# Last block's projections down by tokens: held activations, 512 moving weight columns, 32 sample tokens in fp32 side by side

## Chip, core and metric

One core of one Trainium2 chip. The metric is the time of the program on the device in microseconds (us), lower is better. The kernel before takes 2151.7 us, the median of three runs (2151.05 to 2152.39).

## What is computed

One decoder layer on 256 prompt tokens and 32 sample tokens (8 sequences of 4), all in float32 with `D_MODEL` 2048 and `D_FF` 5632. The change touches the last of its three blocks:

```python
def swiglu(x, w_gate, w_up, w_down):
    return (jax.nn.silu(x @ w_gate) * (x @ w_up)) @ w_down
...
    x = x + FFN_RES * rmsnorm(swiglu(rmsnorm(x, p['g_ffn1_pre']), ...w_ffn1...), p['g_ffn1_post'])
    # mixer: one input projection, mLSTM heads and a depthwise convolution, one output projection
    x = x + rmsnorm(mix, p['g_mix_post'])
    x = x + FFN_RES * rmsnorm(swiglu(rmsnorm(x, p['g_ffn2_pre']), p['w_ffn2_gate'], p['w_ffn2_up'],
                                     p['w_ffn2_down']), p['g_ffn2_post'])
```

## The kernel before

Activations lie by features: 128 features on the partitions, 16 chunks of them (`XC`), all 288 tokens (`TOK`) along the row. Weights come from one stream of 512 KB pieces, each 8 blocks of 128x128 (`CH`), through four slots of `raw`. ScalarE copies a piece to `whi` in fp32r, a form that TensorE takes in one pass (`split_hi`, L1006); VectorE (even pieces) or GpSimd (odd ones) subtracts to get the rest, `wlo` (`split_lo`, L1465, L2033). Activations are split alike, `hh` and `hl` for the hidden layer. TensorE multiplies every block three times, high by high, high by low, low by high (`multiply`, L568 to L570): the weight block is held, the 288 tokens stream. The next piece's high half waits until the piece three before is multiplied, the load of a slot for its `wlo` (L489).

A feed-forward block runs in two halves of 24 and 20 chunks of 128 hidden features. In each half the gate and up tiles come first (`gate_up`: L1585 to L1608 on VectorE, L1105 and L1109 on ScalarE, L2056 on GpSimd), then 16 tiles of the projection down (`down`, `down_body`), 48 pieces in the first half and 40 in the second. Each such tile is one bank of PSUM, evicted by L1647 (first half) or added by L1649 (second).

At the end of the last block the squares are summed over features by matmuls with ones (`post_norm`, L660), a root and a reciprocal give one factor for each token, and transposes (L688) spread these over the partitions. VectorE multiplies and adds the residual for 11 chunks (`last_residual`, L1563, L1564), GpSimd for 5 (L2274, L2276), SyncE stores them (L526, L531). Beside it TensorE computes three prompt states (`prompt_memory`, L871) that ScalarE evicts (L1032) and stores. Two other places have matmuls with 32 held columns, in fp32 and four side by side in the array: `gate_parts` (L754) and `query_memory` (L805).

## Time and profile before

| what | us |
|---|---|
| median of three runs | 2151.7 |
| the profiled execution | 2148.78 |
| its span in the trace | 2147.1 |
| projections down of the last block, first half (48 pieces) | 152.32 |
| the same, second half (40 pieces) | 126.94 |
| from the last of these matmuls to the end | 14.52 |

Durations in a row are of single instructions; on TensorE they overlap, so what one matmul costs is read from where the next begins. A written fp32 matmul stands in the trace as two, each of two passes: the 16 of `gate_parts` are 32 there. A line of the kernel is written L568.

### The profile page before, as it was taken

Reading aid. Unit: us, or ns where it says so; the run is one execution under the profiler, and the core shown is the slowest. Engines: PE = TensorE matmul, PEld = TensorE weight load, DVE = VectorE, ACT = ScalarE, POOL = GpSimd, SP = SyncE. Lnnn points to the kernel's source line nnn. Section 1 sums busy time; section 2 is a strip of 40 time slices with the busy share of each in tenths; the row PEclk is TensorE's granted clock in tenths of the full one; section 3 lists DMA queues with packets and bytes.
Section 4 is the critical chain, followed back from the end, with each engine's and each line's share of the span. In section 5 each row is a group of like instructions: output and inputs, shape, how many; then the busy total and the mean of one; then the engine's idle time right before and its main releaser. Section 6 shows DMA issues by size and latency. Waiting matters only on the chain.

```text
span 2147.1 us, 41436 instructions
## 1 busy us (share of the span) xinstructions
PE 2138.1 (100%) x16212; PEld 2125.4 (99%) x16212; DVE 973.5 (45%) x1432; ACT 889.0 (41%) x1158; POOL 979.6 (46%) x585
## 2 busy tenths in 40 slices
PE   9999999999999999999999999999999999999998
PEld 9999999999999999999999999999999999999998
DVE  6533432223333324977768738533432223333323
ACT  6434333333333334644345446434333333333443
POOL 1444443434444445477757332444443434444444
PEclk9999999999999999999999999999999999999999
DMA  7454555545454544567766654554455555454543
GB/s 252 164 171 161 163 170 168 165 158 172 161 172 159 172 162 151 194 216 241 252 215 227 203 164 153 167 170 162 163 169 169 164 159 171 162 172 157 198 166 127
DMA packets 124986, 379.01 MB, mean 177 GB/s; under 512 B 28860, under 2 KB 36672, under 8 KB 123876
## 3 DMA queue, kind: packets, MB, share of 16 engines
q1 hardware_dynamic: 100320, 351.10, 49.3%
q10 hardware_dynamic: 24452, 26.64, 3.9%
q8 instruction: 62, 1.02, 0.2%
q14 instruction: 24, 0.20, 0.0%
q0 software_dynamic: 128, 0.07, 0.0%
HBM read 362.31 MB, written 15.44 MB: 176 GB/s over the span
## 4 chain that ended last, share of the span: by engine, by line
PE 98%; DVE 1%; ACT 0%; issue 0%; POOL 0%; POOLq 0%
PE bank L570 30%; PE bank L568 30%; PE bank L569 30%; PE bank L634 1%; PE bank L630 1%; PE bank L623 1%; PE bank L932 1%; PE bank L934 1%; PE bank L933 1%; PE bank L805 0%; DVE wlo L1465 0%; PE bank L641 0%; PE bank L787 0%; DVE x_res L1564 0%; DVE x_res L1547 0%; DVE bank L1544 0%
## 5 line engine op out<-in xcount | busy, mean ns | idle before, releaser
L2033 POOL TENSOR_TENSOR wlo<-raw,whi 128x1024 fp32r<-128x1024 f32 x331 | 795.9, 2407 | 809.8 <-ACT whi L1006 716.6
L568 PE MATMUL bank<-xh,whi 128*128 128x288 f32 x3344 | 992.4, 297 | 0.0
L569 PE MATMUL bank<-xl,whi 128*128 128x288 f32 x3344 | 989.0, 296 | 0.0
L570 PE MATMUL bank<-xh,wlo 128*128 128x288 f32 x3344 | 987.0, 295 | 0.0
L1006 ACT ACTIVATE whi<-raw 128x1024 fp32r<-128x1024 f32 x652 | 687.4, 1056 | 588.9 <-PE bank L570 552.5
L1465 DVE TENSOR_TENSOR wlo<-raw,whi 128x1024 fp32r<-128x1024 f32 x323 | 468.6, 1452 | 767.3 <-ACT whi L1006 765.9
L568 PEld LDWEIGHTS bank<-xh,whi 128*128 128x128 f32 x3344 | 631.0, 189 | 3.2 <-issue 2.2
L570 PEld LDWEIGHTS bank<-xh,wlo 128*128 128x128 f32 x3344 | 630.1, 188 | 0.0
L569 PEld LDWEIGHTS bank<-xl,whi 128*128 128x128 f32 x3344 | 629.5, 188 | 0.2
L570 PE MATMUL bank<-hh,wlo 128*128 128x288 f32 x1408 | 417.7, 297 | 0.0
L568 PE MATMUL bank<-hh,whi 128*128 128x288 f32 x1408 | 416.4, 296 | 0.0
L569 PE MATMUL bank<-hl,whi 128*128 128x288 f32 x1408 | 410.7, 292 | 0.0
L569 PEld LDWEIGHTS bank<-hl,whi 128*128 128x128 f32 x1408 | 268.7, 191 | 0.0
L568 PEld LDWEIGHTS bank<-hh,whi 128*128 128x128 f32 x1408 | 264.7, 188 | 0.0
L570 PEld LDWEIGHTS bank<-hh,wlo 128*128 128x128 f32 x1408 | 264.0, 188 | 0.0
L2056 POOL TENSOR_TENSOR scr<-scr 128x288 f32<-128x288 f32 x88 | 74.6, 848 | 207.9 <-ACT scr L1105 207.9
L1109 ACT ACTIVATE hh<-scr 128x288 f32 (+1 forms) x88 | 39.1, 444 | 276.1 <-DVE scr L1606 275.9
L1105 ACT ACTIVATE scr<-scr 128x288 f32<-128x288 f32 x88 | 39.2, 445 | 221.4 <-DVE scr L1585 221.4
L1585 DVE TENSOR_TENSOR scr<-bank,rstd 128x288 f32<-128x288 f32 x176 | 80.2, 456 | 77.0 <-PE bank L570 72.3
L1767 DVE SCALAR_TENSOR_TENSOR bank<-upad,vec,bank 128x256 f32<-128x256 f32 x232 | 92.7, 480 | 0.0
L2046 POOL TENSOR_TENSOR ssq<-ssq,sq 128x288 f32<-128x288 f32 x45 | 37.4, 831 | 79.6 <-ACT sq L1169 54.4
L1608 DVE TENSOR_TENSOR hl<-scr,hh 128x288 f32 (+1 forms) x88 | 40.3, 458 | 63.6 <-ACT hh L1109 63.6
(296 smaller groups left out, 1251.1 us busy)
## 6 DMA issues: line engine op xcount, KB each, us to landing
raw<-stream SPq DMA_DIRECT2D x654, 512.0 KB, 3.6
C<-c_in ACTq DMA_DIRECT2D x4, 2048.0 KB, 9.5
cs_out<-C ACTq DMA_DIRECT2D x4, 2048.0 KB, 8.0
y_out<-x_res SPq DMA_DIRECT2D x7, 288.0 KB, 3.0
bc<-row_copy ACTq DMA_DIRECT2D x4, 448.0 KB, 8.4
conv_out<-upad ACTq DMA_DIRECT2D x4, 302.0 KB, 4.7
upad<-conv_in ACTq DMA_DIRECT2D x4, 272.0 KB, 3.3
dec<-turned_d SPq DMA_DIRECT2D x16, 64.0 KB
```

Source lines behind the costliest of these rows:

```text
L568: pe.matmul(out, wh, mov_hi[:, k, :], start=first, stop=False)
L569: pe.matmul(out, wh, mov_lo[:, k, :], start=False, stop=False)
L570: return pe.matmul(out, wl, mov_hi[:, k, :], start=False, stop=last)
L1006: act.activation(whi[:, g % SLOTS, :], raw[:, g % SLOTS, :], ACT.Copy).then_inc(hi_ready, 1)
L1105: act.activation(scr[:, 2, :], scr[:, f % 2, :], ACT.Sigmoid).then_inc(sig_ready, 1)
L1109: act.activation(hh[:, k, :], scr[:, 4, :], ACT.Copy).then_inc(h_hi, 1)
L1465: dve.tensor_tensor(wlo[:, g % SLOTS, :], raw[:, g % SLOTS, :], whi[:, g % SLOTS, :].bitcast(F32), ALU.subtract).then_inc(lo_ready[g % SLO ...
L1585: ins = dve.tensor_tensor(out, src, rstd[:, :], ALU.mult)
L1608: dve.tensor_tensor(hl[:, k, :], scr[:, 4, :], hh[:, k, :].bitcast(F32), ALU.subtract)\
L1767: ins = dve.scalar_tensor_tensor(out=out, in0=up_prompt(j, SEQ, k), scalar=w, in1=acc, op0=ALU.mult, op1=ALU.add)
L2033: pool.tensor_tensor(wlo[:, g % SLOTS, :], raw[:, g % SLOTS, :], whi[:, g % SLOTS, :].bitcast(F32), ALU.subtract).then_inc(lo_ready[g % SL ...
L2056: pool.tensor_tensor(scr[:, 5 + f % 2, :], scr[:, f % 2, :], scr[:, 2, :], ALU.mult)\
```

## The change

In the last block alone, the projections down hold 128 tokens of `hh` or `hl` and stream 512 columns of weights. A piece becomes 8 output blocks of one hidden chunk, so it is multiplied by 2 token blocks x 2 column blocks x 3 terms = 12 matmuls of 512 columns. Output features are done in two groups of 1024 (`G`), so that the four blocks of a group lie in four banks. The 32 sample tokens go apart, in plain fp32 from `raw`: for each pair of pieces four matmuls with 32 held columns, at four places of the array (`few_rows`), into bank 0. So a slot's load also waits for `part_done`.

The residual is turned to tokens: VectorE transposes the 16 chunks between passes of the first half's gate loop, ScalarE stores them to `turned_x` and loads them back in twelve transfers of 32-float runs. Both gains and the squares are by tokens; the norm's factor is then a scalar of the partition. VectorE finishes all nine output blocks, GpSimd applies the gain to four of them before the end. `conv_stored` and `v_stored` are renamed. The diff, cut:

```diff
+WIDE = 512
+DOWN_BANKS = (((4, 5), (6, 7)), ((1, 2), (3, 4)))
+FEW_BANK = 0
...
+            def pieces_after_few(half):
+                for g in range(DOWN_FROM[half] + SLOTS, min(DOWN_FROM[half] + DOWN_PIECES[half] + SLOTS, PIECES)):
+                    sp.wait_ge(lo_ready[g % SLOTS], g // SLOTS)
+                    sp.wait_ge(part_done, PAIRS_TO[half] + (g - SLOTS - DOWN_FROM[half]) // 2 + 1)
+                    sp.dma_start(raw[:, g % SLOTS, :], stream[g]).then_inc(landed[g % SLOTS], 16)
+            pieces(mixer_to, DOWN_FROM[0] // SLOTS + 1)
+            pieces_after_few(0)
+            pieces((DOWN_FROM[0] + DOWN_PIECES[0]) // SLOTS + 1, DOWN_FROM[1] // SLOTS + 1)
+            pieces_after_few(1)
+            down_t = FFN2_T + FFN_TILES - XC
+            for G in range(2):
+                sp.wait_ge(tile_evicted, down_t + (1 if G == 0 else 6))
+                a, b = (P // 2, 0) if G == 0 else (0, P // 2)
+                sp.dma_start(moved[b:b + P // 2, :], few[a:a + P // 2, G, :]).then_inc(tail_landed, 16)
...
+            sp.wait_ge(y_new, 7)
+            for q in range(Q_GROUP):
+                sp.dma_start(y_out[SEQ:TOK, q * WIDE:(q + 1) * WIDE], xt[NS * q:NS * (q + 1), few_at])\
+                    .then_inc(out_stored, 16)
+            store_block(8, 0, 1, 0)
+            store_block(9, 0, 1, 1)
+            sp.wait_ge(out_stored, 16 * (8 + Q_GROUP))
...
+            def down_by_tokens(g, T, n, h_from, half):
+                def rows(G, k, a, b):
+                    s = (g + G * n + k) % SLOTS
+                    out = bank[DOWN_BANKS[G][a][b]][:, :]
+                    high, low = hh[:, k, a * P:(a + 1) * P], hl[:, k, a * P:(a + 1) * P]
+                    wh, wl = whi[:, s, b * WIDE:(b + 1) * WIDE], wlo[:, s, b * WIDE:(b + 1) * WIDE]
+                    pe.matmul(out, high, wh, start=k == 0, stop=False)
+                    pe.matmul(out, low, wh, start=False, stop=False)
+                    return pe.matmul(out, high, wl, start=False, stop=k == n - 1)
+                def few_rows(G, k):
+                    pe.wait_ge(h_ready, h_from + k + 2)
+                    if k == 0:
+                        pe.wait_ge(tile_evicted, T + 1 if G else T - 3)
+                    for r in range(2):
+                        piece = g + G * n + k + r
+                        pe.wait_ge(landed[piece % SLOTS], 16 * (piece // SLOTS + 1))
+                    for r in range(2):
+                        for b in range(2):
+                            m = NS * (2 * r + b)
+                            s = (g + G * n + k + r) % SLOTS
+                            last = pe.matmul(bank[FEW_BANK][m:m + NS, :], h_few[:, k + r, :],
+                                             raw[:, s, b * WIDE:(b + 1) * WIDE], start=k == 0, stop=k == n - 2,
+                                             skip_group_check=True, tile_position=(0, m))
+                    last.then_inc(part_done, 1)
+                pairs = [(G, k) for G in range(2) for k in range(0, n, 2)]
+                few_rows(0, 0)
+                for m, (G, k) in enumerate(pairs):
+                    if G == 0 and k % CH == 0:
+                        pe.wait_ge(h_ready, h_from + min(n, k + CH))
+                    piece_start(g + G * n + k, 0, None)
+                    if half == 1 and m == len(pairs) - 1:
+                        piece_start(g + G * n + k + 1, 0, None)
+                        for r in range(2):
+                            for b in range(2):
+                                last = rows(G, k + r, 0, b)
+                        last.then_inc(part_done, 1)
+                        for r in range(2):
+                            last = rows(G, k + r, 1, 0)
+                        last.then_inc(part_done, 1)
+                        for r in range(2):
+                            rows(G, k + r, 1, 1).then_inc(piece_done, 1)
+                        continue
+                    for r in range(2):
+                        if r:
+                            piece_start(g + G * n + k + 1, 0, None)
+                        for a, b in TOKEN_BLOCKS:
+                            if G == 1 and k + r == 0 and (a, b) == (1, 1):
+                                pe.wait_ge(tile_evicted, T + 2)
+                            last = rows(G, k + r, a, b)
+                        last.then_inc(piece_done, 1)
+                    if m + 1 < len(pairs):
+                        few_rows(*pairs[m + 1])
...
-            post_norm(2, (4, 5))
-            for h in range(1, H):
-                prompt_memory(h)
+            pe.wait_ge(tile_evicted, FFN2_T + FFN_TILES - XC + 6)
+            prompt_memory(1)
+            pe.wait_ge(sq_ready, 2 * XC + 9)
+            pe.matmul(bank[0][:, 0:1], same_token, stat[:, 8:9], start=True, stop=True).then_inc(norm_row, 1)
+            prompt_memory(2)
+            prompt_memory(3)
...
+            def load_turned(m):
+                if m == 0:
+                    act.wait_ge(turned_stored, 64 * H + 16 * XC)
+                if m < 8:
+                    src = turned_x[:, :, :, NS * m:NS * (m + 1)].rearrange("c q t f -> t (c q) f")
+                    dst = xt[NS * (m % 4):NS * (m % 4 + 1), m // 4 * D_MODEL:(m // 4 + 1) * D_MODEL]
...
+                act.dma_start(dst.rearrange("t (m f) -> t m f", f=NS), src).then_inc(tail_landed, 16)
...
+            def down_by_tokens(g, T, n, half):
+                if half == 1:
+                    load_table(5, ACT.Sqrt)
+                    act.dma_start(gains, gain_row[0:1, :].broadcast_to([P, D_MODEL])).then_inc(tail_landed, 16)
+                    for q in range(Q_GROUP):
...
+                for p in range(2 * n):
+                    split_hi(g + p + LOOK)
+                    if half == 0 and p % 3 == 1 and p // 3 < 12:
+                        load_turned(p // 3)
+                    if half == 1 and p == n + 2:
+                        for m, (a, b) in enumerate(TOKEN_BLOCKS):
+                            square_block(T, m + 2, yt[:, block_at(a, 0, b)], 4 * a + b, m)
+                if half == 1:
...
+                    act.wait_ge(norm_sum, 6)
+                    block_root(0, stat[:, 9:10])
+                    square_block(T, 9, yt[:, block_at(1, 1, 0)], 6, 6)
+                    square_block(T, 10, yt[:, block_at(1, 1, 1)], 7, 7)
+                    square_block(T, 11, few_sum, 8, 8)
+                    act.wait_ge(norm_sum, 7)
+                    block_root(1, stat[:, 10:11])
...
+                            act.activation(h_few[:, k, :], scr[:, 4, SEQ:TOK], ACT.Copy)
...
-            post_root(5, 4.0)
-            act.wait_ge(norm_row, 6)
-            act.activation(rpost[:, :], bank[5][:, 0:TOK], ACT.Copy).then_inc(rpost_ready, 1)
-            for h in range(1, H):
-                store_memory(h)
+            store_memory(1)
+            act.wait_ge(norm_row, 5)
+            block_root(2, bank[0][:, 0:1])
+            store_memory(2)
+            store_memory(3)
...
+                for G in range(2):
+                    for p in range(n):
+                        if p == n - 1:
+                            dve.wait_ge(part_done, PAIRS_TO[half] + (G + 1) * n // 2)
+                            evict_few(G, 1 if half or G == 0 else XC - 8)
+                        split_lo(g + G * n + p + LOOK)
+                    if half == 1 and G == 1:
+                        continue
+                    dve.wait_ge(piece_done, g + (G + 1) * n)
+                    for m, (a, b) in enumerate(TOKEN_BLOCKS):
+                        evict(a, G, b, 1 if half or G == 0 or m < 3 else 0)
+                if half == 0:
+                    return
+                dve.wait_ge(part_done, PAIRS_TO[2] + 1)
+                evict(0, 1, 0, 1)
+                evict(0, 1, 1, 1)
+                dve.wait_ge(part_done, PAIRS_TO[2] + 2)
+                evict(1, 1, 0, 1)
+                dve.wait_ge(sq_ready, 2 * XC + 6)
+                dve.tensor_reduce(stat[:, 9:10], stat[:, 0:4], AX_X, ALU.add).then_inc(norm_sum, 1)
+                dve.wait_ge(tail_landed, TURNED_IN + 16 * (1 + Q_GROUP + 2))
+                dve.tensor_tensor(few_sum[0:P // 2, :], few[0:P // 2, 0, :], moved[0:P // 2, :], ALU.add)
+                dve.wait_ge(norm_sd, 6)
+                dve.reciprocal(nfac[:, 0:1], nsd[:, 0:1]).then_inc(norm_fac, 1)
+                dve.wait_ge(piece_done, PIECES)
+                evict(1, 1, 1, 1)
+                dve.tensor_tensor(few_sum[P // 2:P, :], few[P // 2:P, 1, :], moved[P // 2:P, :], ALU.add)\
+                   .then_inc(tile_evicted, 1)
+                def finish(dst, src, fac):
+                    dve.scalar_tensor_tensor(out=dst, in0=src, scalar=fac, in1=dst, op0=ALU.mult, op1=ALU.add)\
+                       .then_inc(y_new, 1)
+                def gain_and_finish(dst, src, fac, gain_part):
+                    link(dve.scalar_tensor_tensor(out=src, in0=src, scalar=fac, in1=gain_part, op0=ALU.mult, op1=ALU.mult))
+                    dve.tensor_tensor(dst, src, dst, ALU.add).then_inc(y_new, 1)
+                def finish_block(a, G, b):
+                    at_block = block_at(a, G, b)
+                    if G == 0:
+                        finish(xt[:, at_block], yt[:, at_block], nfac[:, a:a + 1])
+                    else:
+                        gain_and_finish(xt[:, at_block], yt[:, at_block], nfac[:, a:a + 1], gains[:, block_at(0, G, b)])
+                dve.wait_ge(norm_fac, 3)
+                dve.wait_ge(y_scaled, 4)
+                finish_block(0, 0, 0)
+                dve.wait_ge(sq_ready, 2 * XC + 8)
+                dve.tensor_reduce(stat[:, 10:11], stat[:, 4:8], AX_X, ALU.add).then_inc(norm_sum, 1)
+                finish_block(0, 0, 1)
+                dve.wait_ge(norm_sd, 7)
+                link(dve.reciprocal(nfac[:, 1:2], nsd[:, 1:2]))
+                finish_block(1, 0, 0)
+                finish_block(1, 0, 1)
+                finish_block(1, 1, 0)
+                finish_block(1, 1, 1)
+                dve.wait_ge(norm_sd, 8)
+                link(dve.reciprocal(nfac[:, 2:3], nsd[:, 2:3]))
+                dve.wait_ge(tile_evicted, T + 11)
+                gain_and_finish(xt[:, few_at], few_sum, nfac[:, 2:3], few_gains)
+                finish_block(0, 1, 0)
+                finish_block(0, 1, 1)
...
+                    if norm_at == 4 and half == 0:
+                        for m in range(5):
+                            gates_up(2 + 2 * m, 4 + 2 * m)
+                            for c in range(4 * m, 4 * m + 4 if m < 4 else 0):
+                                dve.transpose(out=y[:, c, :], in_=x[:, c, :]).then_inc(turned, 1)
+                    else:
+                        gates_up(2 - 2 * half, n // 2)
...
+                    if stage == 2:
+                        for p in range(2 * n):
+                            split_lo(g + p + LOOK)
+                            if half == 1 and p == n + 8:
+                                pool.wait_ge(tail_landed, TURNED_IN + 16 * (1 + Q_GROUP))
+                                for m, (a, b) in enumerate(TOKEN_BLOCKS):
+                                    pool.wait_ge(sq_ready, 2 * XC + m + 1)
+                                    block = yt[:, block_at(a, 0, b)]
+                                    pool.tensor_tensor(block, block, gains[:, block_at(0, 0, b)], ALU.mult)\
+                                        .then_inc(y_scaled, 1)
...
+            down_order = [(CH * G + t, f0 + k) for G in range(2) for k in range(n) for t in range(CH)]
```

VectorE's `evict` is `tensor_copy` in the first half and `tensor_tensor` add in the second, on 128x512; ScalarE's `square_block` is one square with a running sum on 128x512; `block_root` is one root.

## Rows read from the trace of the kernel before

**Rows 1.** The page, part 1: busy time, share and instructions.

```profile
PE 2138.1 (100%) x16212; PEld 2125.4 (99%) x16212; DVE 973.5 (45%) x1432; ACT 889.0 (41%) x1158; POOL 979.6 (46%) x585
```

**Rows 2.** The page, part 4: the chain that ended last, by engine.

```profile
PE 98%; DVE 1%; ACT 0%; issue 0%; POOL 0%; POOLq 0%
```

**Rows 3.** Stretches in us: down first half, down second half, the end.

```profile
core 0: us, PE busy (x) PEld busy (x) DVE busy (x) ACT busy (x) POOL busy (x), PEclk, DMA share, GB/s
...
1599.44:1751.76 152.32, 152.32 (x1155) 152.32 (x1154) 38.36 (x43) 51.37 (x49) 57.44 (x24) 1.00 0.52 168
...
2005.64:2132.58 126.94, 126.94 (x963) 126.94 (x962) 34.33 (x36) 52.60 (x70) 57.86 (x34) 1.00 0.47 156
2132.58:2147.10 14.52, 7.77 (x46) 6.61 (x44) 8.23 (x13) 3.33 (x8) 7.12 (x6) 0.88 0.59 218
```

**Rows 4.** Groups by line, 1599.44 to 1751.76: count, busy us, mean ns, idle before.

```profile
L2033 POOL TENSOR_TENSOR wlo<-raw,whi 128x1024 fp32r<-128x1024 f32 x24 | 57.4, 2394 | 93.8 <-ACT whi L1006 93.8
L1006 ACT ACTIVATE whi<-raw 128x1024 fp32r<-128x1024 f32 x48 | 51.0, 1062 | 97.7 <-PE bank L570 97.7
L1465 DVE TENSOR_TENSOR wlo<-raw,whi 128x1024 fp32r<-128x1024 f32 x24 | 30.1, 1255 | 72.7 <-ACT whi L1006 72.5
```

**Rows 5.** Timeline of TensorE at the end: start us, us, instructions.

```profile
2132.44 0.29 PE L570 MATMUL bank<-hh,wlo 128*128 128x288 f32 x1
...
2135.24 5.35 PE L871 MATMUL bank<-late_kv 128*128 128x256 f32 x24
```

**Rows 6.** Timeline of TensorE around `query_memory` of the first head.

```profile
939.55 0.29 PE L570 MATMUL bank<-xh,wlo 128*128 128x288 f32 x1
939.77 1.93 PE L805 MATMUL bank<-C,qw 128*32 128x256 f32 x32
941.63 0.40 PE L568 MATMUL bank<-xh,whi 128*128 128x288 f32 x1
941.87 0.29 PE L569 MATMUL bank<-xl,whi 128*128 128x288 f32 x1
```

**Rows 7.** The same timeline around `gate_parts`.

```profile
880.41 2.15 PE L754 MATMUL bank<-x_res,gwt 128*32 128x288 f32 x32
882.49 0.40 PE L568 MATMUL bank<-xh,whi 128*128 128x288 f32 x1
```

**Rows 8.** The same, asked from 881.6 on: the last sixteen of them.

```profile
881.41 1.15 PE L754 MATMUL bank<-x_res,gwt 128*32 128x288 f32 x16
```

**Rows 9.** Timeline of VectorE at the end.

```profile
2135.11 0.76 DVE L1563 TENSOR_TENSOR bank<-y,bank 128x576 f32<-128x576 f32 x1 [0.64 <-PE bank L688]
2135.91 0.76 DVE L1564 TENSOR_TENSOR x_res<-bank,x_res 128x576 f32<-128x576 f32 x1
2136.59 0.75 DVE L1563 TENSOR_TENSOR bank<-y,bank 128x576 f32<-128x576 f32 x1
...
2142.92 0.46 DVE L1564 TENSOR_TENSOR x_res<-bank,x_res 128x288 f32<-128x288 f32 x1
```

**Rows 10.** Timeline of the engines' queues at the end: SyncE's last store.

```profile
2143.74 0.70 SPq L526 DMA_DIRECT2D y_out<-x_res  x1
```

**Rows 11.** Timeline of ScalarE at the end: the first square of the norm.

```profile
2132.78 0.28 ACT L1146 ACTIVATE sq<-bank 128x128 f32<-128x128 f32 x1 [3.47 <-PE bank L570]
```

**Rows 12.** Groups by line, whole span: a VectorE form, an eviction by ScalarE, a transpose.

```profile
L1908 DVE SCALAR_TENSOR_TENSOR C<-C,bc,bank 128x512 f32<-128x512 f32 x32 | 21.8, 742 | 13.1 <-PE bank L857 13.1
L1032 ACT ACTIVATE late_c<-bank 128x512 f32<-128x512 f32 x4 | 2.4, 591 | 3.6 <-PE bank L871 3.6
L1840 DVE STREAM_TRANSPOSE qkvo<-scr 128x256 f32<-128x256 f32 x8 | 3.0, 417 | 0.0
```

**Rows 13.** Waits in sum, 1331 to 1599.4 (the first half's gate and up tiles).

```profile
DVE wlo L1465 <- ACT whi L1006: 110.8, 41, 3.8
```

**Rows 14.** DMA issues by line: KB each, median us from issue to landing.

```profile
raw<-stream SPq DMA_DIRECT2D x654, 512.0 KB, 3.6
...
late_kv<-turned_k ACTq DMA_DIRECT2D x1, 768.0 KB, 8.8
```

More of the change, by code:

```diff
@@ L75 @@
 PIECES = FFN2_P + FFN_PIECES
+DOWN_FROM = [FFN2_P + sum(UP_PIECES[:half + 1]) + sum(DOWN_PIECES[:half]) for half in range(2)]
+PAIRS_TO = [0, FF_HALVES[0], sum(FF_HALVES)]
 GAINS = ("g_ffn1_pre", "g_ffn1_post", "g_mix_pre", "g_mix_post", "g_ffn2_pre", "g_ffn2_post")
@@ L2299, in _ffn_pieces @@
         parts.append(_pieces(gu, _order(tiles, FIRST if f0 == 0 else 0)))
-        parts.append(_pieces(down, [(t, f0 + k) for t in range(XC) for k in range(n)]))
+        down_order = [(t, f0 + k) for t in range(XC) for k in range(n)]
+        if by_tokens:
+            down_order = [(CH * G + t, f0 + k) for G in range(2) for k in range(n) for t in range(CH)]
+        parts.append(_pieces(down, down_order))
         f0 += n
```

209 lines of the change are left out of this document (131 added, 78 removed).

## Prediction

> **What bounds the kernel now.** I read the page first, then the stretches of the last block, then the timeline of TensorE, since the change is one of matmul shapes. TensorE is busy for the whole span [rows 1], and the chain that ended last is TensorE's for 98% [rows 2]. In the two stretches that are rewritten it never stops: 152.32 us for 1152 matmuls and 126.94 us for 960 (the windows count a few neighbours), so 132.2 ns each and 279.3 us in all, at a granted clock of 1.00, which is 2.4 GHz [rows 3]. The others wait for it: each weight copy, and through it each subtraction, in sum 97.7, 93.8 and 72.7 us of one stretch [rows 4]. So the price of the change is TensorE's new time in these stretches, plus what happens to the 14.52 us behind them [rows 3], where TensorE no longer leads.
>
> **A 512-column matmul.** Streaming 288 columns at 2.4 GHz takes 120.0 ns, and a matmul costs 132.2, so 12.2 ns come on top. What they belong to no row shows. If they come once for each matmul or weight load, one of 512 columns costs 213.3 + 12.2 = 225.5 ns. If they go with the columns, 132.2 x 512 / 288 = 235.0. If they only show because a load of 128 weights is not quite hidden behind 120 ns, a stream of 213.3 hides it; then the nearest row is the fp32 matmul, where 24 of 2 x 256 columns lie 5.35 us long, 216 ns apart (23 gaps, the last one some 0.38 long), 2.7 above streaming [rows 5], and it costs 216.0. I take 225.5: fp32 matmuls stream each column over two clocks and show no 12 ns, so it is something that a full-rate stream meets, and the load of the weights, which is 128 columns in both shapes, is the other reader beside it. This is a choice, and both ends stay for the range. There are 88 pieces x 12 = 1056: 238.2 us (228.1 to 248.2).
>
> The Trainium skill, in TensorE: Matmul & The Clock Gate, section Back-to-back issue gap, gives N/2.4 + 2.5 ns. The fp32 rows agree (216); the full-rate ones don't (132.2 where it says 122.5). By it 1056 matmuls would be 227.9 us, which is nearly the low end; it is rival (b) below.
>
> **The sample tokens.** 44 visits (12 + 12 + 10 + 10 pairs) of four fp32 matmuls with 32 held columns. The kernel has this shape twice. `query_memory` is four such rounds, in the trace 32 instructions in 8 sets of four. From the last ordinary matmul before to the second behind it are 941.87 - 939.55 = 2.32 us [rows 6]; two ordinary ones (0.26) off leaves 2.056. `gate_parts` has 288 columns in place of 256 and takes 882.49 - 880.41 = 2.08 against 941.63 - 939.77 = 1.86 [rows 6, 7]: 27.5 ns more for each set and 32 columns, so a set of four costs two clocks for each column, and the four do run side by side. Eight sets of 256 columns at 213.3 + 2.7 are 1.728, which leaves 0.328 us for a visit: entering, draining, and reloading full weights. That it belongs to the visit and not to the sets shows in `gate_parts`: its first four sets took 881.41 - 880.41 = 1.00 us for 0.96 of streaming [rows 7, 8]. A new visit is two sets of 512 columns: 2 x (426.7 + 2.7) = 0.859, plus 0.328 = 1.187 us. Were all of the 2.056 spread over the sets (257 each, 43.7 above streaming), it would be 0.941. I take 1.187, which is 52.2 us for 44 (41.4 at the other end).
>
> The Trainium skill says in TensorEngine Tiling (Array Packing), Key Properties, that a change of tiling mode drains TensorE. The 0.328 us agree, and the rule speaks against this change: it pays the drain 88 times, in and out, where one visit for more pairs would pay it less often.
>
> **Sum of the two stretches.** 238.2 + 52.2 = 290.4 us against 279.3: +11.1. The columns alone explain it: a piece streamed 24 x 288 = 6912 and now 12 x 512 = 6144 and its half of a visit's 2048, 7168. Twelve fewer fixed costs for each piece save 0.146 us, the switch costs 0.164.
>
> **What must stay covered.** The high copy of piece p+3 starts with piece p, takes 1.06 us, the subtraction 1.26 or 2.39 [rows 4]; pieces of 12 x 0.2255 = 2.7 us and a visit for two still leave more than 8 us for 3.5. The load of a slot now waits also for `part_done`, behind which nothing but later loads is queued on SyncE: it is issued 1.2 us into pair j, lands 3.6 us later [rows 14], and TensorE wants it at pair j+2, 13.2 us in; even at the 8.8 us of the slowest big transfer [rows 14] there is room. The twelve reloads of x in 128-byte runs go by ScalarE's queue; the row with such runs, 768 KB in 8.8 us [rows 14], is three times one of them. If they did delay a load beyond that room, each pair would wait. On VectorE the wait for `part_done` at a group's end holds back one eviction of bank 0 and a subtraction; TensorE needs bank 0 only 5.4 us later. The four evictions of a group take 4 x 0.61 = 2.4 us in a stretch where VectorE idles 72.7 us over 24 subtractions [rows 4]. Sixteen transposes, four at a time, are 4 x 0.45 = 1.8 us (417 ns for 256 columns [rows 12]), and a subtraction of that stage waits 110.8/41 = 2.7 us on the mean [rows 13]; TensorE has three pieces in hand there. `h_few` adds a copy of 32 columns on ScalarE. GpSimd's four products of 512 columns come once. All at nothing; the price if a cover fails is a few us.
>
> **The end.** Before, the last matmul begins at 2132.44 [rows 5], VectorE ends at 2143.38 [rows 9], 10.94 later, and 3.7 us go to the last store, issued at 2143.74 [rows 10]. After: a bank is readable 0.34 us after the last matmul begins [rows 11], with 512 columns 0.43. At 576 columns a VectorE instruction that needs the one before starts 0.80 behind it, another 0.68 [rows 9]; 1.04 ns for each column (0.76 against 0.46) makes 0.73 and 0.61 at 512, and the form with a scalar some 0.05 more (742 ns [rows 12]). The list behind the last piece: eviction 0.61, half of the sample sum 0.61, four blocks with one instruction 2.64, three tiny ones 0.6, five blocks with two instructions 5 x 1.39 = 6.95: 11.4. VectorE comes about 0.3 late, as it still has an addition and a reciprocal from before. So it ends 12.1 us after the last matmul's start, 1.2 later than before. ScalarE's squares (591 ns for an eviction of that size [rows 12]) lie beside it, GpSimd no longer helps at the end, and norm matmuls and transposes leave the path. The last store has 256 KB in place of 144; I keep 3.7. So +1.2, with -1 to +3.
>
> **Total.** 2148.8 (profiled) + 11.1 + 1.2 = 2161.1. The median of the runs is 2.9 above the profiled one, so 2164.0.
>
> **Rivals.** (a) The 12.2 ns go with the columns: +10.0, 2174. For it: the fp32 matmul at half rate lacks them. Against it: nothing in the trace, since all full-rate streams have 288. (b) They are the weight load's, and hidden: -10.1, 2154, no change that can be measured. For it: 120 ns is the shortest stream here that must hide a load. (c) Faster: longer streams cover all that is fixed, the 12.2 ns and the entering and leaving of a visit, 216.0 and 0.941: -20.9, 2143. The point from which it turns: 1056 a + 44 b must be under 278.1 us, so with b = 1.187 a would have to be 213.8 ns, which is pure streaming; with b = 0.941, 224.2. Against it the drain in both tiled groups, which doesn't shrink with columns. Cheap visits alone: 2153. (d) The four don't run side by side, the change doesn't do what it says: 8 x 0.429 + 0.328 = 3.76 us a visit, +113, 2277; the slope of 27.5 ns speaks against it [rows 6, 7]. (e) TensorE waits for a slot or a bank: with 1 us for each pair +44, 2208.
>
> **Chances.** Forecast (2158 to 2170) 0.46; (a) 0.22; (b) 0.16; (c) 0.06; cheap visits alone 0.04; (d) 0.02; (e) or another wait 0.04. A measurement tells about 0.2%, 4.3 us, from no change. Under 2147.4 lies (c): 0.06. From there to 2156.0 (b) and cheap visits, with a little of the forecast: 0.22. Above: 0.72. The range 2149 to 2177 takes in the forecast, (a), (b) and cheap visits, and leaves out (c), (d), (e), some 0.12.
>
> **What would show it.** In the profile after: the distance of two 512-column matmuls (225, 235 or 216 ns) and the length of the two stretches (290 us); from the last full matmul before a visit to the second after it 1.19 us beyond two ordinary ones; no idle time of TensorE but these; VectorE's last instruction 12.1 us after the last matmul's start. I am wrong if the distance is under 224 ns together with visits under 1 us, or if TensorE waits for `whi`, `wlo` or `raw`.

## The result, and the profile after

The changed kernel takes 2172.1 us at the median of four runs (2171.1 to 2173.1), the kernel before, run beside it, 2151.4 (2150.5 to 2152.4): ratio 1.0099, 95% interval 1.0087 to 1.0112, 20.7 us slower. The forecast was 2164.0 with 2149 to 2177: the direction and the range held, and one term, the 512-column matmuls, was 8.5 us too small.

The profiled run took 2173.0 us (span 2171.3; before 2148.8 and 2147.1). Its three stretches, in the columns of [rows 3]:

```profile
core 0: us, PE busy (x) PEld busy (x) DVE busy (x) ACT busy (x) POOL busy (x), PEclk, DMA share, GB/s
1603.61:1766.80 163.19, 163.19 (x770) 110.39 (x769) 33.79 (x33) 51.28 (x50) 57.55 (x24) 1.00 0.53 171
2020.66:2156.62 135.96, 135.96 (x642) 92.01 (x641) 33.33 (x34) 45.41 (x54) 53.40 (x23) 1.00 0.45 163
2156.62:2171.30 14.68, 5.83 (x27) 4.50 (x25) 11.71 (x21) 4.50 (x12) 0.00 (x0) 0.91 0.60 214
```

Against [rows 3] the first half of the last projection down is 10.9 us longer, the second 9.0, the end 0.2: +20.1 us, which is the 20.7 of the medians but for 0.6. TensorE is still busy from end to end in both stretches at a granted clock of 1.00, which is 2.4 GHz, so these 20 us are work, not waiting. What the work costs shows in TensorE's timeline around one visit (start us, duration, the instruction; the eight matmuls of a visit stand in one row):

```profile
1609.94 0.40 PE L757 MATMUL bank<-whi,hl 128*128 128x512 f32 x1
1610.17 0.40 PE L758 MATMUL bank<-wlo,hh 128*128 128x512 f32 x1
1610.50 1.06 PE L771 MATMUL bank<-raw,h_few 128*32 128x512 f32 x8
1611.49 0.50 PE L756 MATMUL bank<-whi,hh 128*128 128x512 f32 x1
1611.83 0.40 PE L757 MATMUL bank<-whi,hl 128*128 128x512 f32 x1
1612.07 0.40 PE L758 MATMUL bank<-wlo,hh 128*128 128x512 f32 x1
1612.30 0.39 PE L756 MATMUL bank<-whi,hh 128*128 128x512 f32 x1
1612.53 0.39 PE L757 MATMUL bank<-whi,hl 128*128 128x512 f32 x1
```

Two neighbours lie 0.23 us apart (1611.83, 1612.07, 1612.30, 1612.53); over both stretches the distance is 234 ns at the median and 233.6 on the mean of those that touch no visit, where 288 columns had 132.2. From the last ordinary matmul ahead of the visit to the second behind it are 1611.83 - 1610.17 = 1.66 us (1.661 at the median of all visits); two ordinary distances off leaves 1.194. So 1056 x 0.2336 = 246.7 us and 44 x 1.194 = 52.5: 299.2, which is the length of the two stretches, against 279.3. (What was expected of the experiments below was written with 233.9 for the distance.)

The end, on VectorE (the first and the last of its rows, and SyncE's last store), which answers to [rows 9, 10]:

```profile
2157.09 0.67 DVE L1729 TENSOR_TENSOR y<-bank,y 128x512 f32<-128x512 f32 x1
...
2158.50 0.75 DVE L1780 SCALAR_TENSOR_TENSOR x_res<-y,nfac,x_res 128x512 f32<-128x512 f32 x1
...
2167.17 0.74 DVE L1784 SCALAR_TENSOR_TENSOR y<-y,nfac,spare 128x512 f32<-128x512 f32 x1
2167.95 0.69 DVE L1785 TENSOR_TENSOR x_res<-y,x_res 128x512 f32<-128x512 f32 x1
```

```profile
2167.70 1.32 SPq L570 DMA_DIRECT2D y_out<-x_res  x2
```

VectorE ends at 2168.64, 12.25 us after the last matmul of the stretch began (2156.39), and the span 2.7 us later.

One thing in this profile is no part of the change. All that TensorE waited for in the whole span (us in total, times, longest):

```profile
PE bank L683 <- POOL ident L2377: 2.0, 1, 2.0
PE bank L959 <- DVE ml L2197: 1.9, 1, 1.9
PE bank L1095 <- ACT scr L1216: 0.9, 1, 0.9
```

The second of them is in the mixer, in code that did not change, and was not in the profile of before; it comes and goes (three of the four experiments on the kernel before show it, at 1.8 and 1.9 us). With the lower clock behind it (0.57 from 1202 to 1206, where the kernel before has 1.00) and 0.5 us at the start, this execution is 3.9 us behind by 1335. That fits the difference between the 24.2 us of the two profiled runs and the 20.7 of the medians. The rows of the last block are later by it, not longer.

The weights did come under pressure, without reaching TensorE. The waits of ScalarE in the second half (2020.66 to 2156.62); before, the idle time ahead of the high copies ended with TensorE [rows 4]:

```profile
ACT whi L1109 <- DMA raw<-stream: 54.1, 18, 8.0
ACT whi L1109 <- PE bank L758: 22.0, 15, 1.6
```

A slot of `raw` is now given back only behind a visit, so each load is issued later and the copy meets it in flight: SyncE waited for visits 42 times in the two stretches, 252 us in all. The longest wait, 8.0 us, ends at 2037.5, after the two loads of `late_kv` and the five of the gains were issued (2022.3 to 2026.0). Of DMA issues by line (KB each, median us from issue to landing) those are:

```profile
late_kv<-turned_v ACTq DMA_DIRECT2D x1, 768.0 KB, 6.6
late_kv<-turned_k ACTq DMA_DIRECT2D x1, 768.0 KB, 9.8
...
spare<-gain_row ACTq DMA_DIRECT2D x4, 64.0 KB, 11.4
```

The pieces in hand covered it here.

### The profile page after: what moved, and what is told of

It is laid out like the page before. It is cut to its first block, busy times and chain, and to the rows that moved or that the text cites. A ratio compares the mean times of both kernels' runs of the same rounds, so it can differ in the third digit from the quotient of the medians.

```text
span 2171.3 us, 39770 instructions
## 1 busy us (share of the span) xinstructions
PE 2158.3 (99%) x15490; PEld 2048.2 (94%) x15490; DVE 1008.7 (46%) x1447; ACT 885.1 (41%) x1188; POOL 967.3 (45%) x567
## 4 chain that ended last, share of the span: by engine, by line
PE 97%; DVE 2%; ACT 0%; issue 0%; POOL 0%; DVEq 0%; POOLq 0%; ACTq 0%
PE bank L610 25%; PE bank L612 25%; PE bank L611 25%; PE bank L756 4%; PE bank L758 4%; PE bank L757 4%; PE bank L771 2%; PE bank L676 1%; PE bank L672 1%; PE bank L665 1%; PE bank L1032 1%; PE bank L1034 1%; PE bank L1033 1%; DVE wlo L1633 1%; PE bank L683 0%
## 5 line engine op out<-in xcount | busy, mean ns | idle before, releaser
L612 PE MATMUL bank<-hh,wlo 128*128 128x288 f32 x704 | 208.7, 296 | 0.0
L610 PE MATMUL bank<-hh,whi 128*128 128x288 f32 x704 | 208.0, 296 | 0.0
L611 PE MATMUL bank<-hl,whi 128*128 128x288 f32 x704 | 205.2, 292 | 0.0
L756 PE MATMUL bank<-whi,hh 128*128 128x512 f32 x352 | 143.7, 408 | 0.0
L758 PE MATMUL bank<-wlo,hh 128*128 128x512 f32 x352 | 139.5, 396 | 0.0
L757 PE MATMUL bank<-whi,hl 128*128 128x512 f32 x352 | 139.0, 395 | 0.0
L611 PEld LDWEIGHTS bank<-hl,whi 128*128 128x128 f32 x704 | 134.2, 191 | 0.0
L610 PEld LDWEIGHTS bank<-hh,whi 128*128 128x128 f32 x704 | 132.2, 188 | 0.0
L612 PEld LDWEIGHTS bank<-hh,wlo 128*128 128x128 f32 x704 | 131.9, 187 | 0.0
L756 PEld LDWEIGHTS bank<-whi,hh 128*128 128x128 f32 x352 | 66.0, 187 | 50.7 <-issue 36.9
```

The source lines that it names most:

```text
L610: pe.matmul(out, wh, mov_hi[:, k, :], start=first, stop=False)
L611: pe.matmul(out, wh, mov_lo[:, k, :], start=False, stop=False)
L612: return pe.matmul(out, wl, mov_hi[:, k, :], start=False, stop=last)
L756: pe.matmul(out, high, wh, start=k == 0, stop=False)
L757: pe.matmul(out, low, wh, start=False, stop=False)
L758: return pe.matmul(out, high, wl, start=False, stop=k == n - 1)
```

## Experiments

My theory after this profile: everything beyond the forecast is the streamed column, 0.454 ns each in place of 0.417 and a constant; the visits are as worked out. (With 233.6 ns the line through the two lengths is 0.452 ns for each column and 1.9 ns for each matmul; these are used below, and the expectations have 0.454 and 1.4.) The rivals: a constant for each load of weights that grew for another reason (the load no longer hides, the values, the memory's other readers), or visits that aren't what they seem.

Totals are read against the kernel before that ran beside them: 2149.3 us for experiments 1 to 4 and 6 to 9, 2150.7 for 5 and 10, 2149.7 for 11 and 12. The changed kernel was 20.7 us above its own. Experiments 1 to 3 and 6 to 9 are one run each, the others 4 to 10.

**1. Most of the visits left out.** In `few_rows`, on top of the changed kernel; a long matmul gives the signal (`part_done`) of a visit that is gone:

```diff
                         for b in range(2):
+                            if k not in (0, n - 2):
+                                continue
...
```

> Leaves out the sample tokens' matmuls of 36 of the 44 visits (the first and the last of each group stay), so the sample tokens' output is not the reference's. Theory: a visit costs 1.19 us wherever it stands and nothing waits behind it, so 36 x 1.19 = 42.9 us go and the two stretches take 299.2 - 42.9 = 256.3 us; the matmuls of 512 columns stay 234 ns apart. Rival, contention (the extra nanoseconds come from what the visits read or leave queued): the distance falls toward 225.5 ns and about 9 us more go. Rival, a cover fails (pieces of 2.81 us are too short for the splits): less than 35 us go and TensorE waits for whi or wlo.

2126.9 us, 22.4 under the kernel before and so 43.1 less than the changed one, for 36 visits (42.9 were expected). The first half:

```profile
1599.37:1738.70 139.33, 139.33 (x612) 108.75 (x610) 34.28 (x33) 51.43 (x50) 57.76 (x24) 1.00 0.62 202
```

20 visits fewer there took 163.2 - 139.3 = 23.9 us, 1.19 for each, as the timeline said. The distance of the others stayed 234 ns, so a visit does not slow its neighbours. In the second half TensorE stood twice, ahead of 2011 and 2014.4, for 0.3 us each, by its waits for `wlo` and for `raw<-stream`: without visits there was less slack.

**2. One of the four side by side.** Only the first of four matmuls of each set is issued:

```diff
                         for b in range(2):
+                            if k and (r, b) != (0, 0):
+                                continue
...
```

> In each visit but the first of a group only one of the four sample matmuls is left, so the sample tokens' output is not the reference's. Theory: the four run side by side and a visit is paid for its sets and its entering and leaving; three fewer beside each other save only the steps of some 7 ns, at most 0.04 us a visit: 40 visits fall by 0 to 2 us in all. Rival, the four share a stream's bandwidth: a visit falls by up to three quarters of 0.86 us, 0.64 us, which is 26 us in all.

2168.0 us. The visit, now of two matmuls:

```profile
1619.52 0.40 PE L758 MATMUL bank<-wlo,hh 128*128 128x512 f32 x1
1619.85 1.05 PE L773 MATMUL bank<-raw,h_few 128*32 128x512 f32 x2
1620.82 0.50 PE L756 MATMUL bank<-whi,hh 128*128 128x512 f32 x1
1621.16 0.40 PE L757 MATMUL bank<-whi,hl 128*128 128x512 f32 x1
```

Three quarters of the sample work gone, and it is 1.64 us from 1619.52 to 1621.16, against 1.66; over 40 visits that is under 1 us, where the rival had 26. The four do run side by side; what costs is the stream of 2 x 512 columns over two clocks each and the way in and out.

**3. Each stream of 512 as two of 256**, with the weights named again for each:

```diff
-                    pe.matmul(out, high, wh, start=k == 0, stop=False)
...
+                    for c, (held, moving) in enumerate(((high, wh), (low, wh), (high, wl))):
+                        for q in range(2):
+                            part = slice(q * WIDE // 2, (q + 1) * WIDE // 2)
+                            last = pe.matmul(out[:, part], held, moving[:, part], ...
```

> Each matmul of 512 columns is issued as two of 256 with the same held block, twice as many weight loads for the same columns. Theory, the extra goes with the columns: 132.2 ns at 288 and 233.9 at 512 lie on 1.4 ns + 0.454 ns a column, so one of 256 costs 117.6, a pair 235.3, and the two stretches grow by 1056 x 1.4 = 1.5 us. Rival, the extra is per weight load or per matmul of this shape (20.6 ns above streaming): 106.7 + 20.6 = 127.3, a pair 254.6, and the stretches grow by 21.9 us.

2171.9 us, the first half:

```profile
1600.25:1764.67 164.42, 164.42 (x1346) 141.11 (x1345) 34.41 (x33) 51.42 (x50) 57.51 (x24) 1.00 0.53 171
```

Twice the instructions for the same columns, and 1.2 us more in 163. A half costs 117.7 ns, a pair 235.4. A constant of 12 ns for each instruction would have added some 7 us to this stretch (576 more of them). So the cost follows the columns: the line through 288 (132.2) and 512 (233.6), 0.452 ns for each column and 1.9 ns for an instruction, gives 117.7 at 256.

**4. One visit for four pieces** in place of two, which pays the way in and out half as often:

```diff
-                    pe.wait_ge(h_ready, h_from + k + 2)
+                    if k % 4:
+                        return
+                    pe.wait_ge(h_ready, h_from + k + 4)
...
```

> One visit for four pieces in place of two: the same sample matmuls, 22 visits of four sets in place of 44 of two. Theory, 0.33 us of a visit are entering, draining and reloading: 22 x 0.33 = 7.3 us go, from 2172 to about 2165, still slower than before (2151.4), and the visit is 2.05 us. Rival, the fixed part belongs to the sets: nothing changes. Rival, a new wait: a visit now needs all four slots of raw landed, and their next loads are issued only behind it, so TensorE waits at the next visit and the gain is given back.

2167.7 us (2165.9 to 2168.6), ratio to the kernel before 1.0084 (1.0067 to 1.0101). The first half fell to 159.1 us, 4.1 for 12 visits fewer: 0.34 each, near the 0.328 read from [rows 6]. The second half did not follow: 138.7 us in place of some 132.6. Four stretches of its start, one of them again in part, and all that TensorE waited for from 1600 on:

```profile
2000.00:2018.00 18.00, 18.00 (x130) 15.90 (x129) 6.93 (x11) 7.08 (x11) 5.60 (x3) 1.00 0.33 108
2018.00:2028.00 10.00, 8.67 (x38) 6.64 (x36) 1.72 (x2) 4.24 (x4) 4.74 (x2) 1.00 1.04 408
2028.00:2033.00 5.00, 2.68 (x16) 0.68 (x16) 1.11 (x1) 1.06 (x1) 1.69 (x2) 0.58 0.38 112
2033.00:2040.00 7.00, 7.00 (x31) 4.97 (x24) 1.10 (x1) 1.06 (x1) 0.69 (x1) 0.82 0.65 223
...
2030.10:2033.00 2.90, 2.68 (x16) 0.68 (x16) 0.00 (x0) 1.06 (x1) 1.66 (x1) 0.50 0.03 11
```

```profile
PE bank L773 <- DMA raw<-stream: 3.6, 1, 3.6
PE bank L1097 <- ACT scr L1218: 0.9, 1, 0.9
```

Between 2018 and 2028 the DMA engines are full (share 1.04, 408 GB/s, where the stretch before has 0.33 and 108), and a block of weights comes 3.6 us late. TensorE stands from 2026.7 to 2030.3. The granted clock is 0.50 behind it, its lower level (1.2 GHz); the stretches of 0.58 and 0.82 are mixtures of the two levels, and the first of them begins within the stop. So work at less than full speed follows the wait: of the 6.1 us that the second half is too long, 3.6 are the wait. What fewer visits save, fewer visits also take from the room that hides a load: a slot is held for four pieces.

**5. The same, with the gains' transfers later** (behind the 10th piece and more in place of ahead of the first):

```diff
+                    if half == 1 and p == 9:
+                        act.dma_start(gains, gain_row[0:1, :].broadcast_to([P, D_MODEL])).then_inc(tail_landed, 16)
...
```

> As quads (sample tokens multiplied once per four pieces, 12 visits fewer), and the five transfers that spread the last norm's gains over the partitions are issued later in the second half (after its 10th, 14th, 15th, 18th and 19th piece) instead of ahead of its first. In quads TensorE waited 3.6 us at 2026.3 for a block of weights, and its clock was down for some 5 us behind that. Theory (the broadcasts beside the 1.5 MB load of the late keys and values hold up the weights): the wait and the lower clock go, the second half takes 136.0 - 10 x 0.33 = about 132.7 us instead of 138.4, and the total is about 2163 to 2165, from 2167.7; still above the kernel before. Rival (the 1.5 MB load alone does it): the wait stays above 2 us and the total at 2166 to 2169.

2164.6 us (2163.7 to 2168.4), ratio 1.0060 (1.0044 to 1.0075). The total is the first theory's, but the profiled run, at 2168.4 the longest of the four, shows the rival's wait and a second one:

```profile
2029.98 3.33 PE L773 MATMUL bank<-raw,h_few 128*32 128x512 f32 x16 [2.21 <-DMA raw<-stream]
...
2059.33 1.92 PE L773 MATMUL bank<-raw,h_few 128*32 128x512 f32 x16 [1.14 <-DMA raw<-stream]
```

So the gains are a part of the collision and not all of it; the loads of `late_kv` make a wait too, and with a slot held for four pieces a single late block is enough. How often it happens in runs without a profile stays open. Either way the kernel before is faster by 14 us.

**6. The kernel before, with 256 of its 288 columns streamed** in the last projections down (chunks but the first and last):

```diff
-                pe.matmul(out, wh, mov_hi[:, k, :], start=first, stop=False)
+                pe.matmul(out, wh, mov_hi[:, k, 0:cols], start=first, stop=False)
...
```

> The kernel before, whose last projections down stream 256 columns (the prompt) in place of 288 for all but the first and last hidden chunk of each run, so the sample tokens' output is not the reference's. It prices the sample tokens where they are cheapest: as 32 more columns behind held weights. Theory, 1.4 ns + 0.454 ns a column: 1920 matmuls fall from 132.2 to 117.6 ns, 28 us go and the two stretches take 251 us. Then the prompt costs the same in both layouts (2112 x 117.6 = 248.4 us against 1056 x 233.9 = 247.0) and the whole loss is that of the sample tokens, 30.9 us here and 52.5 us as visits. Rival, a load of 128 weights is not hidden behind so short a stream: the distance stays near 132 ns and less than 5 us go.

2124.1 us; the stretches take 137.8 and 115.0 us, 118.5 ns for a 256-column matmul: 26.4 us less than before. That is what the 32 sample tokens cost as extra columns in most chunks, some 29 in all; as visits they cost 52.5. The prompt's tokens cost nearly the same either way: 2112 x 118.5 = 250 us before, 1056 x 233.6 = 247 after. The whole loss is the sample tokens.

**7. 32 held columns instead of 128** in the long matmuls:

```diff
+                    if 0 < k < n - 1:
+                        out, high, low = out[0:NS, :], high[:, 0:NS], low[:, 0:NS]
```

> The 512-column matmuls hold 32 columns in place of 128 for all but the first and last hidden chunk of a run, so most of the output is not the reference's; a weight load is a quarter as long. Theory, the stream itself takes 0.454 ns a column: they stay 234 ns apart. Rival, the weight load that lies beside a stream slows it: the 20.6 ns above streaming fall to about a quarter, the distance to 219 ns and the two stretches by some 14 us.

2163.5 us. With a quarter of the weights to load, the distance is 232 ns, where the rival had 219:

```profile
1605.73 0.39 PE L760 MATMUL bank<-wlo,hh 128*32 128x512 f32 x1
1606.05 1.06 PE L773 MATMUL bank<-raw,h_few 128*32 128x512 f32 x8
1607.05 0.41 PE L758 MATMUL bank<-whi,hh 128*32 128x512 f32 x1
1607.30 0.40 PE L759 MATMUL bank<-whi,hl 128*32 128x512 f32 x1
1607.54 0.39 PE L760 MATMUL bank<-wlo,hh 128*32 128x512 f32 x1
```

A part of the visit shrinks with the held block, and I take it for the reload: from the first matmul behind a visit to the next are 0.26 us here and 0.34 in the changed kernel. The load is not what makes a stream of 512 columns longer than 213 ns, but for 2 ns.

**8. Two-byte operands** in the long matmuls, on data of no meaning:

```diff
+                    few_bytes = ssq[:, :].bitcast(mybir.dt.bfloat16)
+                    high = low = few_bytes[:, 2 * TOK - P:2 * TOK]
+                    wh = wl = few_bytes[:, 0:WIDE]
...
```

> The 512-column matmuls take both operands as bf16 from one small tile (two hidden chunks' first values) in place of fp32r from the weights' slots; the copies and their waits stay, the output is not the reference's. It tells whether the 0.454 ns a column are those of four-byte values at full rate. Theory, they are: 512 columns of two bytes cost 213.3 + 2 to 3 = 216 ns, the two stretches fall by 1056 x 18 = 19 us. Rival, any full-rate stream has them (the clock that is granted, the writing of sums): it stays 234 ns.

2146.9 us, and the distances are 216:

```profile
1609.71 0.38 PE L759 MATMUL bank<-ssq 128*128 128x512 bf16 x1
1609.93 0.38 PE L760 MATMUL bank<-ssq 128*128 128x512 bf16 x1
1610.14 0.38 PE L761 MATMUL bank<-ssq 128*128 128x512 bf16 x1
1610.36 0.38 PE L759 MATMUL bank<-ssq 128*128 128x512 bf16 x1
```

The same shape with the same held columns goes at 216 ns, 0.422 for a column, at the same granted clock. But the edit changed two things together: the type of the operands, and the place they are read from, one small tile in place of the slots of weights and `hh`. Experiment 11 shows that places matter too. So four-byte operands are the likely source of the rest, and it isn't shown that they are the only one.

**9. All weights of the last block zero**, the schedule as it was:

```diff
-                act.activation(whi[:, g % SLOTS, :], raw[:, g % SLOTS, :], ACT.Copy).then_inc(hi_ready, 1)
+                act.activation(whi[:, g % SLOTS, :], raw[:, g % SLOTS, :], ACT.Copy, scale=0.0 if g >= FFN2_P else 1.0)\
...
```

> In the last block all weight parts are zero (a factor 0 in the copy, a piece less itself in the subtraction), so that the hidden values and the sums are zero as well; the same instructions, the last block's output is not the reference's. It tells whether the 0.454 ns a column come from what the numbers are. Theory, they don't: 132.2 ns at 288 columns and 234 at 512 stay. Rival, the array is slowed by its load without the granted clock showing it: 122.5 and 216 ns, the last block 70 us shorter.

2169.4 us with distances of 132.2 and 234 ns: the values don't matter here.

**10. The low-order products with two-byte operands**, in the kernel before. Experiment 8 suggested a version that would beat both. Beside the products, it unrolls loops of the last block, adds two-byte buffers and moves `wlo`:

```diff
+                if two_byte(g):
+                    pe.matmul(out, whi[:, g % SLOTS, j * P:(j + 1) * P], hh[:, k, :], start=first, stop=False)
+                    pe.matmul(out, both[:, PIECE + j * P:PIECE + (j + 1) * P], hl16[:, k, 0:TOK],
...
+                    return pe.matmul(out, both[:, j * P:(j + 1) * P], hb[:, k, :], start=False, stop=last)
```

> The kernel before (weights held, 288 columns streamed), with one thing changed in the last block's two projections down: of the three products, high x high stays in four bytes; low activations x high weights and high activations x low weights have two-byte (bf16) operands on both sides. ScalarE makes one more copy of each block of weights (two-byte, some 1.06 us in 3.17 us of TensorE). Theory (what a 512-column stream of four-byte operands takes beyond 216 ns goes with four-byte operands, and with columns): 1408 of 2112 matmuls fall from 132.2 ns to 288 x 0.422 = 121.5, the stretches from 279.3 to about 264, the total by 15 us to about 2134 to 2136, under both kernels. Rival (each change between four-byte and two-byte operands costs TensorE time of its own, or a load of weights of two bytes does not hide as well): the distance stays at 132 ns or rises, the total is 2149 or more. Second rival (ScalarE's added copies come late): TensorE waits for whi appear in the stretches, and the gain is under 8 us.

2167.5 us (2164.9 to 2168.8), 17 slower than before, ratio 1.0070 (1.0056 to 1.0083). The rewritten stretches were shorter, but by 3.7 us in place of 15, with no wait of TensorE in them, so the second rival is out; the time was lost in stages that nobody had edited, where the distance of 288-column matmuls rose from 132.2 to 133.3 or 134.4 ns outside the mixer. The code of TensorE was the same in those stages, but their buffers lay at other addresses, since I had moved `wlo`.

**11. The kernel before, with `wlo` moved and nothing else:**

```diff
-        wlo = sb("wlo", [P, SLOTS, PIECE], F32R)
...
+        wlo = place("wlo", [P, SLOTS, PIECE], F32R)
         sq_at = arena[0]
```

> The kernel before with one thing changed: the four buffers of low-order weights (wlo, 16 KB in each partition) are allocated behind the vectors instead of beside whi, so that they and what lay behind them have other addresses in SBUF; not one instruction is added or taken away. In low_bf16 the distance between 288-column matmuls rose from 132.2 to 133.3-134.7 ns in stages whose code was not changed, and wlo had been moved in the same way. Theory (the addresses do it): distances of 133 to 135 ns over the whole kernel, the total 2163 to 2171. Rival (something else in low_bf16, such as its two-byte buffers or the longer program): distances of 132.2 and a total within 3 us of the kernel before.

2177.6 us (2177.5 to 2178.0) beside 2149.7, ratio 1.0128 (1.0111 to 1.0145): 28 us lost by two lines that allocate. The two halves of the last projection down, against 152.32 and 126.94 [rows 3]:

```profile
1619.68:1774.70 155.02, 155.02 (x1156) 155.02 (x1155) 38.31 (x43) 51.33 (x49) 57.30 (x24) 1.00 0.51 165
2032.66:2161.70 129.04, 129.04 (x962) 129.04 (x961) 33.98 (x36) 52.61 (x70) 57.67 (x34) 1.00 0.46 154
```

134.4 ns for each matmul at a granted clock of 1.00 and with the same instructions. Outside the mixer every stage has either this distance or 133.3 ns, which makes 11.2 us up to the mixer and 11.1 behind it. The mixer is 7 us longer, and holds the stop of 1.8 us named above. So the addresses matter. They don't settle the size alone. The same 100 us of the last block's gate and up tiles, in the kernel before, here and in experiment 10 (whose buffers of this stage lie as here), hold 759, 752 and 746 matmuls:

```profile
1420.00:1520.00 100.00, 100.00 (x759) 100.00 (x758) 39.74 (x48) 38.59 (x47) 43.31 (x24) 1.00 0.50 165
1420.00:1520.00 100.00, 100.00 (x752) 100.00 (x751) 39.11 (x48) 38.33 (x47) 42.82 (x24) 1.00 0.50 166
1420.00:1520.00 100.00, 100.00 (x746) 100.00 (x745) 40.09 (x47) 40.06 (x55) 42.56 (x24) 1.00 0.51 165
```

In experiment 10 the distance is 133.3 ns up to 1372, where TensorE waits 0.6 us for `wlo`, and 134.4 behind it. With `wlo` at its old place all runs have 132.2 in this stage, behind such a wait too (0.8 us in experiment 12). What decides between the two higher distances stays open; which of the buffers, and which bits of an address, wasn't tried.

**12. Experiment 10 with `wlo` back in its place:**

```diff
-        wlo16 = place("wlo16", [P, SLOTS, 2 * PIECE], BF16, arena[0])
-        wlo = place("wlo", [P, SLOTS, PIECE], F32R)
+        wlo = sb("wlo", [P, SLOTS, PIECE], F32R)
...
+        wlo16 = place("wlo16", [P, SLOTS, 2 * PIECE], BF16, WLO_AT)
```

> low_bf16 with wlo back at its old address (its two-byte view lies on the same bytes); all else as in low_bf16. There three matmuls of the last projections down took 390 ns together, against 396.6 in the kernel before, and the two stretches 150.3 and 125.3 us against 152.3 and 126.9. Theory (the addresses cost low_bf16 its 2.2 ns in every matmul elsewhere): the other stages are back at 132.2 ns, the stretches take 276 us or less, and the total is 2142 to 2147, under both kernels. Rival (the higher distances come with the two-byte operands or the longer program): the other stages stay at 134 ns, the total at 2164 to 2168.

2147.8 us (2146.8 to 2151.4) beside 2149.7, ratio 0.9991 (0.9981 to 1.0001). The other stages are back at 132.2 ns, so the penalty of experiment 10 was the addresses. The stretches:

```profile
1600.46:1751.66 151.20, 151.20 (x1156) 117.45 (x1155) 38.03 (x44) 93.97 (x95) 56.97 (x24) 1.00 0.52 170
2005.49:2131.35 125.86, 125.86 (x963) 97.73 (x961) 33.15 (x37) 86.78 (x108) 56.74 (x34) 1.00 0.48 159
```

277.1 us against 279.3, and 2 us less in all, with an interval that still touches no change; both are just outside what I had expected (276 us or less, and 2142 to 2147). Two of three products with two-byte operands took 1.1 ns off the mean of three, not two thirds of 10.7. So 0.422 ns for a column, seen where every matmul is of two bytes and 512 columns, does not hold for mixed streams of 288. Whether the changes of type, the shorter stream or the places that are read take it back stays open.

## Why the prediction was right and where it failed

**A 512-column matmul: this step failed.** It took the 12.2 ns beyond pure streaming as a constant for each matmul, 225.5 ns, and so 238.2 us for 1056. They measured 233.6 ns and 246.7 us, 8.5 more, which is the whole error of the stretches but 0.3. Rival (a), per column, was right, within 1.4 ns of its 235.0: the total, 2172.1, lies outside the forecast's own 2158 to 2170 and near (a)'s 2174. The reason that I gave for the constant, the load of the weights beside the stream, is refuted by experiments 3 (twice the loads, 1.2 us in 163) and 7 (a quarter of the load, 1.6 ns less); the fp32 rows of 216 ns that spoke for it are two clocks for a column, and so were no row for a full-rate stream of four bytes. The trace of before had nothing to decide with, all its full-rate streams being 288 long, so that 0.22 for (a), half of the forecast's chance, was too little. By the Trainium skill's N/2.4 + 2.5 ns, its gap of an isolated matmul (TensorE: Matmul & The Clock Gate, Back-to-back issue gap), the distance would be 215.8: the two-byte streams of experiment 8 agree (216), the four-byte ones don't (233.6). Rival (b), which came to nearly that figure, is out.

**The visits: right.** Predicted 1.187 us, measured 1.194; four side by side, shown by experiment 2; a fixed part of 0.33 beside the sets, shown by experiment 4 (0.34). The rule of the Trainium skill that a change of tiling mode drains TensorE (TensorEngine Tiling (Array Packing), Key Properties) agrees: the matmul ahead of a visit and the visit are 0.33 us apart, where others are 0.23. Experiment 7 adds that some 0.08 us of it go with the width of the held block.

**The sum by columns: right in its counts, wrong in its prices.** Before, 2112 x 288 columns at 0.4524 ns are 275.2 us, and 2112 x 1.92 ns another 4.1. After, 1056 x 512 columns are 244.6 us, the streams of 44 visits 37.8, the way in and out of them 44 x 0.335 = 14.7, and 1056 x 1.92 ns 2.0. So columns cost 7.2 us more, the switch 14.7, and halving the count of matmuls gives back 2.0: +19.9, as measured. The forecast had it give back 12.9 (1056 x 12.2 ns): the saving of 0.146 us a piece that was to pay nearly all of the switch is 0.023.

**What must stay covered: right for this kernel, by less than it said.** TensorE waited for no `raw`, `whi` or `wlo` in the two stretches. But the working looked at the reloads of x and not at what stands at the start of the second half: two loads of `late_kv` and five of gains, four of these 11.4 us in flight at the median. ScalarE waited 8.0 us for one block there; experiments 1 and 4 show TensorE itself held up near the start of that half when the slack is smaller, for 0.3 and 3.6 us.

**The end: right on VectorE, 1.0 too long on the last store, +1.2 in sum against +0.2.** VectorE ended 12.25 us after the last matmul's start (12.1 predicted). The last store took 2.7 us to the end of the span, not 3.7: I had carried over the old one though the issuing and the layout were new.

**Total.** Stretches +19.9 (predicted +11.1), end +0.2 (+1.2): from 2148.8 that is 2168.9, with the 3.9 us of the mixer and the start 2172.8, and 2173.0 was measured. From the median of before, 2151.4, it is 2171.5, against 2172.1. The range held because (a) was inside it.

## What to carry to other kernels

Count streamed columns before anything else, those of small side jobs included: a few extra moving columns behind weights that are held anyway (32 of 288, some 29 us) were far cheaper in this kernel than the same tokens in a tiled mode of their own (52.5 us). When a cost beyond pure streaming is seen at a single length, a constant and a slope are equally open, and the forecast should give both like chances or get a second length measured. And look at every large transfer that shares a stretch with a stream of weights: ScalarE waited 8.0 us for its block beside them here; a slot held for two pieces had room for that, one held for four did not (experiment 4).

## What was not expected of the hardware

- Full-rate four-byte streams cost 0.452 ns for a column and 1.9 ns for each matmul (256, 288 and 512 columns: 117.7 or 118.5, 132.2, 233.6 ns) at a granted clock of 1.00; two-byte ones of 512 columns, read from another place, 216 ns. Neither the held width (232 with 32) nor the values (234 with zeros) explain it.
- The same instructions with buffers at other addresses in SBUF take 133.3 or 134.4 ns for 288 columns in place of 132.2, and change from one to the other within a stage. Over this kernel that is 22 us outside the mixer, as much as the change that was studied. A kernel whose allocation shifts by an edit should have the distance of its untouched matmuls compared first.
- One stop of TensorE of 3.6 us was followed by matmuls at a granted clock of 0.50, and the stretch from 2033 to 2040 still has 0.82 (experiment 4); behind the stop of 1.9 us in the mixer it was 0.57 from 1202 to 1206. So a wait costs more than its length.
